# The low parts of two of every expert's twelve weight chunks move from VectorE to GpSimd

## The chip, the core and the metric

The kernel runs on one core of a Trainium2 chip. The metric is device time in microseconds (us). Before the change three runs took 3057.0, 3067.05 and 3070.22 us, median 3067.05 us. A core has five engines that work beside each other, each through its own list of instructions in order: TensorE (PE: matmuls; its weight loads are PEld), VectorE (DVE), ScalarE (ACT), GpSimd (POOL), and SyncE (SP), which here only starts DMA transfers. They wait for each other through semaphores.

## The reference

One step of a two-layer backbone on 128 context tokens and 512 latent tokens of width 1024. Each layer mixes tokens (mLSTM, short convolution, neighbourhood attention) and then runs an expert-choice feed-forward block, which is all that matters here:

```
N_EXPERTS = 16;  MOE_FF = 1024;  cap = 2 * n_tok // N_EXPERTS      # 16 context + 64 latent tokens
aff = softmax(h @ w_router)
gate, idx = lax.top_k(swapaxes(aff, 1, 2), cap)                    # each expert picks its tokens
xg = h[idx]                                                        # gathered tokens
a = einsum('becd,edf->becf', xg, w_gate)
u = einsum('becd,edf->becf', xg, w_up)
y = einsum('becf,efd->becd', silu(a) * u, w_down) * gate[..., None]
x = x + gt2 * scatter_add(y, idx)
```

Everything is float32. w_gate, w_up and w_down are 1024 x 1024 for each of 16 experts in each of two layers.

## The kernel before

**Splitting.** A float32 product is made of three faster ones: a weight w is split into a high part (w rounded to the type fp32r) and a low part (w minus the high part), the activations likewise, and PE adds high·high, high·low and low·high. So each weight that arrives by DMA needs two elementwise passes before PE can finish with it.

**Chunks.** An expert's weights come in twelve chunks of 1 MB, each a tile of 128 x 2048: chunks 0 to 7 are w_gate and w_up, in the order gate, gate, up, up for the first half of the hidden columns and again for the second, and chunks 8 to 11 are w_down. There are 384 chunks in the two layers. One chunk g goes through this line:

- SP (`load`, L643) starts its DMA into one of four slots of the tile `ring`, as soon as the low part of chunk g-4 has been made (semaphore `slot_used`). SP keeps the order of the chunks.
- ACT (`high`, L1497) copies the slot to one of three buffers of high parts (`w_hi` 0, `w_hi` 1, `w_third`) once the chunk has landed, PE has used the high part of chunk g-3, and the low part of chunk g-3 has been made.
- DVE (`low`, L2344) subtracts the high part from the slot into one of three buffers of low parts, once the high part is there and PE is done with chunk g-3. Both inputs are in SBUF. That frees the slot.
- PE does four matmuls high·high (L1370), four with the activations' low part (L1373), then waits for the weight's low part and does four with it (L1378).

**What else an expert holds.** DVE, ACT and PE run one expert after the other with this other work between the chunks. Experts come in quads: an expert's position is its number modulo 4. After chunk 5 and chunk 8 PE turns the activations (`turn_act`, L1343), which waits for DVE's `act_row` (L2369). ACT and DVE split the turned rows; DVE's half, `act_lo` (L2376), stands behind the low part of chunk 7 and of chunk 10 in DVE's list, and PE waits for it ahead of chunks 8 and 10. At positions 0 and 2 (but for expert 0) PE spreads the outputs of the two experts before back to the tokens (L1335, after chunks 2 to 6, eight steps in two PSUM banks), and DVE adds each step to x (`add_latent`, L2335, in its list behind the low parts of chunks 4 to 8). Step n of the spread waits for the addition of step n-2. At position 3 DVE makes the tables that pick the next quad's tokens behind the low part of chunk 3 (`picks`, L2308 and L2309), and PE gathers those tokens after chunks 8 to 11; the last expert of a layer has neither.

**GpSimd.** During token mixing GpSimd makes high and low parts of the weights there (`split`, L698 and L700, same 128 x 2048 tiles). Ahead of the experts it makes five small low parts (L790); then it has nothing to do until the next layer's first weights.

Of the kernel before, what the change touches and what calls it, by code (L numbers as in the profile page):

```python
# [14 lines left out]
F32 = mybir.dt.float32  # L15
F32R = mybir.dt.float32r
ALU = mybir.AluOpType
# [65 lines left out]
EXP_CHUNKS = 12  # L83
FFN_CHUNKS = NE * EXP_CHUNKS
NW = 3
# [15 lines left out]
def ring_slot(l, q):  # L101

    return (l * RING_LAYER + q) % NSLOT
# [38 lines left out]
def step_program(nc, xT, cond, const, prm, rowp, biasT, ckT, cv, c0, w_if, ada_w, w_in, w_pa, w_pb, w_pc,  # L142
                 w_o, w_router, w_gate, w_up, w_down, yT, new_k, new_v, new_cn, new_m, nv_dram, x_dram):
    with ExitStack() as ctx:
        def sb(name, shape, dtype=F32):
            return ctx.enter_context(nc.sbuf_tensor(name, shape, dtype))

        def signal(name, per_layer, unit=1):
            return Signal(ctx.enter_context(nc.semaphore(name)), per_layer, unit)

        def semaphore(name):
            return ctx.enter_context(nc.semaphore(name))
# [3 lines left out]
        ring = sb("ring", [P, NSLOT, CHUNK])  # L156
# [186 lines left out]
        w_his = [w_hi[:, 0, :], w_hi[:, 1, :], w_third[:, 0, :]]  # L343
        w_los = [w_lo[:, 0, :], w_lo[:, 1, :], w_third[:, 1, :]]
# [3 lines left out]
        slot_used = [semaphore(f"slot{s}_used") for s in range(NSLOT)]  # L348
# [124 lines left out]
        ff_hi_ready = signal("ff_hi_ready", FFN_CHUNKS)  # L473
# [10 lines left out]
        pool_passed = semaphore("pool_passed")  # L484
# [68 lines left out]
        def split_used(l, si):  # L553

            return filled(l, ends[SPLITS[si]])
# [43 lines left out]
        def ff_slot(l, g):  # L599

            return ring_slot(l, R_EXP + g)
# [9 lines left out]
        def last_split(b):  # L611

            return MIX_SPLITS - 1 - (MIX_SPLITS - 1 - b) % 2

        def ff_hi_free(l, g):

            if g < 2:
                return split_used(l, last_split(g))
            return ff_hi_used[g % NW].at(l, g // NW)

        def ff_lo_free(l, g):

            if g < 2:
                return split_used(l, last_split(g))
            return ff_done[g % NW].at(l, g // NW)
# [60 lines left out]
        def _(pool):  # L686
# [18 lines left out]
            for l in range(DEPTH):  # L705
# [82 lines left out]
                for t in range(NTILE):  # L788
                    pool.wait_ge(*tok_copied.at(l, 2 * t + 2))
                    pool.tensor_tensor(tok_lo[:, t, :], h_tok[:, t, :], tok_hi[:, t, :].bitcast(F32),  # L790
                                       ALU.subtract).then_inc(tok_low.sem, 1)
                pool.wait_ge(*newk_out.at(l, 1))
            pool.wait_ge(*layer_x.at(DEPTH - 1, 1))
            pool.dma_start(yT.rearrange("(k p) t -> p k t", p=P), x[:, :, :]).then_inc(stored, 16)  # L794
# [672 lines left out]
        def _(act):  # L1467
# [22 lines left out]
            def high(l, g):  # L1490

                act.wait_ge(*ff_landed(l, g))
                if g != 2 or l:
                    act.wait_ge(*ff_hi_free(l, g))
                if g >= NW:
                    act.wait_ge(*ff_lo_ready(l, g - NW))
                act.activation(w_his[g % NW], ring[:, ff_slot(l, g), :], ACT.Copy).then_inc(ff_hi_ready.sem, 1)  # L1497
# [368 lines left out]
        def _(dve):  # L1866
# [471 lines left out]
            def low(l, g):  # L2338

                dve.wait_ge(*ff_hi_ready.at(l, g + 1))  # L2340
                if g != 2 or l:
                    dve.wait_ge(*ff_lo_free(l, g))
                s = ff_slot(l, g)
                dve.tensor_tensor(w_los[g % NW], ring[:, s, :], w_his[g % NW].bitcast(F32),  # L2344
                                  ALU.subtract).then_inc(slot_used[s], 1)

            def expert(l, e):
                quad, i = e // 4, e % 4
                for c in range(EXP_CHUNKS):
                    if EXP_CHUNKS * e + c >= NW:  # L2350
                        low(l, EXP_CHUNKS * e + c)
                    if e and c < 2:
                        output_lows(l, e - 1, c)
# [55 lines left out]
            for l in range(DEPTH):  # L2409
# [69 lines left out]
                for e in range(NE):  # L2479
                    expert(l, e)  # L2480
# [106 lines left out]
```

## Time and profile before

| | |
|---|---|
| median of three runs | 3067.05 us |
| the profiled execution's own time | 3066.96 us |
| its span | 3065.2 us |
| PE busy | 2902.5 us, 95% |
| DVE busy | 1787.0 us, 58% |
| ACT busy | 1370.4 us, 45% |
| POOL busy | 544.6 us, 18% |
| low parts of the experts on DVE (L2344) | 384 in two groups, 584.1 + 293.1 us |

How to read it: the shares are means over stages that are bound by different engines. The 32 experts run from 942 to 1571 us and from 2415 to 3043 us of the span, and in these stretches PE is busy nearly without a break while POOL has nothing. A busy PE there means that a wait for weights or activations becomes time only when it is longer than the lead that the other engines have on PE. In the rows below, a timeline row is: start us, us, engine, line, operation, output<-inputs, shape, count, and in brackets the engine's idle time before it with what ended it. A row of a stretch is: stretch, its length, and the busy time (with the count) of PE, PEld, DVE, ACT and POOL, then the granted clock of TensorE (1.00 is full), the busy share of the DMA engines, and GB/s.

### The profile page before, as it was taken

How to read it: one execution, taken by the hardware profiler on the slowest of the kernel's cores; microseconds unless marked ns; L12 is line 12 of the kernel's file. 1: busy time of each engine (PE TensorE's matmuls, PEld its weight loads, DVE VectorE, ACT ScalarE, POOL GpSimd, SP SyncE). 2: the span in 40 equal slices, each digit the busy share in tenths (PEclk: the TensorE clock that was granted, in tenths of full speed). 3: DMA queues.
4: the chain of work that ended last, by engine and by line, in shares of the span. 5: the costliest groups of instructions: out<-in, count | busy, mean ns of one | idle time of the engine just before them, and what ended most of it. 6: DMA issues, size and time to landing. Idle time of an engine off the chain costs nothing.

```text
span 3065.2 us, 41344 instructions
## 1 busy us (share of the span) xinstructions
PE 2902.5 (95%) x17186; PEld 2361.0 (77%) x17186; DVE 1787.0 (58%) x2039; ACT 1370.4 (45%) x1759; POOL 544.6 (18%) x215
## 2 busy tenths in 40 slices
PE   3999899999989999999989999999999899999998
PEld 2969888888886666767669698899998667666665
DVE  3651334224427989898976513451242798989797
ACT  2153331111127777776761433301110777777775
POOL 2414223213220000000024143232332100000000
PEclk7989999999999999999999899999999999999999
DMA  8523446466526979897985234422343498989896
GB/s 247 98 28 69 97 93 176 151 169 175 157 84 236 341 275 350 280 343 275 345 267 97 28 69 91 91 47 46 79 83 117 154 347 288 349 276 346 284 336 233
DMA packets 333691, 583.84 MB, mean 190 GB/s; under 512 B 14208, under 2 KB 98176, under 8 KB 333376
## 3 DMA queue, kind: packets, MB, share of 16 engines
q1 hardware_dynamic: 291312, 500.21, 54.7%
q10 hardware_dynamic: 33888, 60.04, 6.0%
q0 software_dynamic: 8304, 20.95, 2.1%
q8 instruction: 136, 2.23, 0.3%
q14 instruction: 51, 0.42, 0.0%
HBM read 567.49 MB, written 9.45 MB: 188 GB/s over the span
## 4 chain that ended last, share of the span: by engine, by line
PE 83%; DMA 6%; DVE 4%; issue 2%; ACT 2%; SPq 1%; POOL 1%; DVEq 1%; POOLq 0%; ACTq 0%
PE ps L862 26%; PE ps L1370 10%; PE ps L1373 10%; PE ps L1378 10%; PE ps L826 6%; PE ps L906 3%; DMA ring<-w_down 2%; DMA arena<-ada_w 2%; PE ps L1287 2%; PE ps L1139 2%; PE ps L1120 1%; DMA arena<-nv_copy 1%; PE ps L1037 1%; PE ps L930 1%; DVE w_lo L2344 1%
## 5 line engine op out<-in xcount | busy, mean ns | idle before, releaser
L2344 DVE TENSOR_TENSOR w_lo<-ring,w_hi 128x2048 fp32r<-128x2048 f32 x256 | 584.1, 2288 | 100.3 <-ACT w_hi L1497 99.5
L1497 ACT ACTIVATE w_hi<-ring 128x2048 fp32r<-128x2048 f32 x256 | 486.4, 1909 | 72.7 <-DMA ring<-w_up 24.1
L862 PE MATMUL ps<-h_hi,w_hi 128*128 128x320 f32 x1632 | 509.6, 312 | 2.6 <-DVE arena L2105 2.0
L862 PE MATMUL ps<-h_lo,w_hi 128*128 128x320 f32 x1632 | 506.5, 310 | 0.0
L862 PE MATMUL ps<-h_hi,w_lo 128*128 128x320 f32 x1632 | 506.5, 310 | 0.0
L698 POOL CAST w_hi<-ring 128x2048 fp32r<-128x2048 f32 (+1 forms) x74 | 141.4, 1911 | 1432.8 <-PE ps L1378 644.5
L700 POOL TENSOR_TENSOR w_lo<-ring,w_hi 128x2048 fp32r<-128x2048 f32 (+1 forms) x74 | 344.9, 4661 | 76.4 <-issue 75.4
L1560 ACT ACTIVATE arena<-ps,par 128x640 f32<-128x640 f32 x80 | 63.4, 795 | 570.4 <-PE ps L862 541.9
L862 PEld LDWEIGHTS ps<-h_hi,w_hi 128*128 128x128 f32 x1632 | 308.5, 189 | 8.9 <-issue 6.1
L2344 DVE TENSOR_TENSOR w_third<-ring,w_third 128x2048 fp32r<-128x2048 f32 x128 | 293.1, 2290 | 34.8 <-ACT w_third L1497 33.8
L862 PEld LDWEIGHTS ps<-h_lo,w_hi 128*128 128x128 f32 x1632 | 308.4, 189 | 0.0
L862 PEld LDWEIGHTS ps<-h_hi,w_lo 128*128 128x128 f32 x1632 | 308.3, 189 | 0.0
L1497 ACT ACTIVATE w_third<-ring 128x2048 fp32r<-128x2048 f32 x128 | 244.7, 1911 | 35.4 <-DMA ring<-w_gate 22.1
L2204 DVE TENSOR_TENSOR arena<-ps,arena 128x640 f32<-128x640 f32 x48 | 39.6, 825 | 366.1 <-PE ps L826 366.1
L1370 PE MATMUL ps<-w_hi,xg_hi 128*80 128x512 f32 x768 | 215.7, 403 | 0.0
L1373 PE MATMUL ps<-w_hi,xg_lo 128*80 128x512 f32 x768 | 213.7, 401 | 0.0
L1378 PE MATMUL ps<-w_lo,xg_hi 128*80 128x512 f32 x768 | 210.8, 397 | 0.0
L1373 PEld LDWEIGHTS ps<-w_hi,xg_lo 128*80 128x80 f32 x768 | 116.1, 151 | 66.2 <-issue 4.2
L1378 PEld LDWEIGHTS ps<-w_lo,xg_hi 128*80 128x80 f32 x768 | 115.2, 150 | 65.6 <-issue 3.0
L1370 PEld LDWEIGHTS ps<-w_hi,xg_hi 128*80 128x80 f32 x768 | 111.3, 150 | 54.5 <-issue 1.6
L826 PE MATMUL ps<-arena_r,ring_r 128*128 128x320 f32 x384 | 119.6, 312 | 0.0
L794 POOL DMA_DIRECT2D yT<-x x1 | 1.0, 966 | 657.7 <-DVEq L2486 657.7
(334 smaller groups left out, 5490.8 us busy)
## 6 DMA issues: line engine op xcount, KB each, us to landing
ring<-w_gate SPq DMA_DIRECT2D x128, 1024.0 KB, 5.6
ring<-w_up SPq DMA_DIRECT2D x128, 1024.0 KB, 6.1
ring<-w_down SPq DMA_DIRECT2D x128, 1024.0 KB, 6.8
ring<-w_in SPq DMA_DIRECT2D x64, 1024.0 KB, 13.3
arena<-ada_w ACTq DMA_DIRECT2D x40, 1024.0 KB, 7.0
arena<-ada_w SPq DMA_DIRECT2D x8, 1024.0 KB, 16.3
arena<-biasT ACTq DMA_DIRECT2D x16, 512.0 KB, 8.7
ring<-w_o SPq DMA_DIRECT2D x8, 1024.0 KB, 11.7
```

The lines of the kernel that those rows point to most:

```text
L698: pool.tensor_copy(w_hi[:, b, 0:n], ring[:, s, 0:n]).then_inc(hi_ready, 1)
L700: pool.tensor_tensor(w_lo[:, b, 0:n], ring[:, s, 0:n], w_hi[:, b, 0:n].bitcast(F32), ALU.subtract).then_inc(slot_used[s], 1)
L826: last = pe.matmul(ps[:, bank(u) + half, 0:HALF], w, y[:, k, at], start=(k == 0 and part == 0), stop=(k == KB - 1 and part == 2))
L862: last = pe.matmul(ps[:, bank(u) + half, 0:HALF], w[:, k, f0:f0 + P], a[:, k, at], start=(k == 0 and part == 0), stop=(k == KD - 1 and par ...
L906: last = pe.matmul(ps[:, bank(u0 + t), j * CC:(j + 1) * CC], a[:, k, at], w[:, k, :], start=(k == 0 and part == 0), stop=(k == KD - 1 and ...
L1139: last = pe.matmul(ps[:, 7, 0:HALF], w[:, k, f], a[:, k, at], start=(k == 0 and n == 0), stop=(k == KD - 1 and n == 2))
L1370: pe.matmul(ps[0:CAP, b, :], a_hi[:, 4 * kh + k, :], hi[:, k, :], start=(kh == 0 and k == 0), stop=False)
L1373: last = pe.matmul(ps[0:CAP, b, :], a_lo[:, 4 * kh + k, :], hi[:, k, :], start=False, stop=False)
L1378: last = pe.matmul(ps[0:CAP, b, :], a_hi[:, 4 * kh + k, :], lo[:, k, :], start=False, stop=(kh == 1 and k == 3))
L1497: act.activation(w_his[g % NW], ring[:, ff_slot(l, g), :], ACT.Copy).then_inc(ff_hi_ready.sem, 1)
L1560: return act.activation(cols(out), pair_ps(u), func, bias=bias, scale=scale)\
L2344: dve.tensor_tensor(w_los[g % NW], ring[:, s, :], w_his[g % NW].bitcast(F32), ALU.subtract).then_inc(slot_used[s], 1)
```

## The change

For chunk 3 and chunk 9 of each expert (the fourth and the tenth) the low part leaves DVE's list and enters GpSimd's, behind its five small low parts. GpSimd takes the 32 of a layer in order. Each waits for the same two things as on DVE: the chunk's high part and PE's being done with chunk g-3. It writes the same buffer and frees the same slot.

```diff
+        def on_pool(g):
+            return g % EXP_CHUNKS in (3, 9)
@@ block.gpsimd, at the end of each layer, behind tok_lo
+                for g in range(FFN_CHUNKS):
+                    if on_pool(g):
+                        s = ff_slot(l, g)
+                        pool.wait_ge(*ff_hi_ready.at(l, g + 1))
+                        pool.wait_ge(*ff_lo_free(l, g))
+                        pool.sem_inc(pool_passed, 1)
+                        pool.tensor_tensor(w_los[g % NW], ring[:, s, :], w_his[g % NW].bitcast(F32),
+                                           ALU.subtract).then_inc(slot_used[s], 1)
@@ block.vector, expert(l, e)
-                    if EXP_CHUNKS * e + c >= NW:
+                    if EXP_CHUNKS * e + c >= NW and not on_pool(c):
                         low(l, EXP_CHUNKS * e + c)
```

GpSimd's list where the first layer's experts run, before (a row names line, operation, output<-inputs, shape and the semaphores waited for; `ff_hi_ready` is a chunk's high part, `ff_done` PE's being done with a buffer):

```order
101 L700 TENSOR_TENSOR w_lo<-ring,w_hi 128x2048
102 L790 TENSOR_TENSOR tok_lo<-arena,tok_hi 128x1024 [waits tok_copied] x5
103 L698 CAST w_hi<-ring 128x2048 [waits slot3_landed,ff_done1,newk_out,ff_done0]
104 L700 TENSOR_TENSOR w_lo<-ring,w_hi 128x2048
105 L698 CAST w_hi<-ring 128x2048 [waits slot0_landed]
```

The same place now:

```order
101 L704 TENSOR_TENSOR w_lo<-ring,w_hi 128x2048
102 L794 TENSOR_TENSOR tok_lo<-arena,tok_hi 128x1024 [waits tok_copied] x5
103 L802 TENSOR_TENSOR w_lo<-ring,w_hi 128x2048 [waits ff_hi_ready,ff_done0] x32
104 L702 CAST w_hi<-ring 128x2048 [waits slot3_landed,ff_done1,newk_out,ff_done0]
105 L704 TENSOR_TENSOR w_lo<-ring,w_hi 128x2048
```

Thirty-two low parts stand between the small ones and the next layer's first weight; all use buffer 0 of the high and low parts, since 3 and 9 are multiples of 3.

DVE's list in expert 1, a position 1, from chunk 7's `act_lo` to chunk 11, before (L2344 is a chunk's low part, L2369 `act_row`, L2376 `act_lo`):

```order
586 L2376 TENSOR_TENSOR act_lo<-ps,act_hi 128x320 [waits actT_hi]
587 L2344 TENSOR_TENSOR w_third<-ring,w_third 128x2048 [waits ff_done2,ff_hi_ready]
588 L2344 TENSOR_TENSOR w_lo<-ring,w_hi 128x2048 [waits ff_done0,ff_hi_ready]
589 L2369 SCALAR_TENSOR_TENSOR act_row<-ps,arena_rest,rstd 80x512 [waits silu_ready]
590 L2344 TENSOR_TENSOR w_lo<-ring,w_hi 128x2048 [waits ff_done1,ff_hi_ready]
591 L2376 TENSOR_TENSOR act_lo<-ps,act_hi 128x320 [waits actT_hi]
592 L2344 TENSOR_TENSOR w_third<-ring,w_third 128x2048 [waits ff_done2,ff_hi_ready]
```

The same place now (all lines of DVE stand 12 further down):

```order
583 L2388 TENSOR_TENSOR act_lo<-ps,act_hi 128x320 [waits actT_hi]
584 L2356 TENSOR_TENSOR w_third<-ring,w_third 128x2048 [waits ff_done2,ff_hi_ready]
585 L2381 SCALAR_TENSOR_TENSOR act_row<-ps,arena_rest,rstd 80x512 [waits silu_ready]
586 L2356 TENSOR_TENSOR w_lo<-ring,w_hi 128x2048 [waits ff_done1,ff_hi_ready]
587 L2388 TENSOR_TENSOR act_lo<-ps,act_hi 128x320 [waits actT_hi]
588 L2356 TENSOR_TENSOR w_third<-ring,w_third 128x2048 [waits ff_done2,ff_hi_ready]
```

The low part of chunk 9 is gone from the front of `act_row`; `act_lo` still stands behind the low part of chunk 10.

DVE's list in expert 2, a position 2, chunks 2 to 5, before (L2335 is `add_latent`):

```order
597 L2344 TENSOR_TENSOR w_third<-ring,w_third 128x2048 [waits ff_done2,ff_hi_ready]
598 L2344 TENSOR_TENSOR w_lo<-ring,w_hi 128x2048 [waits ff_done0,ff_hi_ready]
599 L2344 TENSOR_TENSOR w_lo<-ring,w_hi 128x2048 [waits ff_done1,ff_hi_ready]
600 L2335 SCALAR_TENSOR_TENSOR x<-ps,mod,x 128x512 [waits spread_ps] x2
601 L2344 TENSOR_TENSOR w_third<-ring,w_third 128x2048 [waits ff_done2,ff_hi_ready]
602 L2335 SCALAR_TENSOR_TENSOR x<-ps,mod,x 128x512 [waits spread_ps]
```

The same place now:

```order
593 L2356 TENSOR_TENSOR w_third<-ring,w_third 128x2048 [waits ff_done2,ff_hi_ready]
594 L2356 TENSOR_TENSOR w_lo<-ring,w_hi 128x2048 [waits ff_done1,ff_hi_ready]
595 L2347 SCALAR_TENSOR_TENSOR x<-ps,mod,x 128x512 [waits spread_ps] x2
596 L2356 TENSOR_TENSOR w_third<-ring,w_third 128x2048 [waits ff_done2,ff_hi_ready]
597 L2347 SCALAR_TENSOR_TENSOR x<-ps,mod,x 128x512 [waits spread_ps]
```

The low part of chunk 3 is gone, and the first two additions stand behind the low part of chunk 4 as before.

## Rows read from the trace of the kernel before

**Rows 1.** Stretches of experts 8, 9, 10 and 11 (positions 0 to 3).

```profile
1257.80:1302.10 44.30, 44.30 (x231) 30.56 (x230) 38.17 (x37) 28.26 (x26) 0.00 (x0) 0.96 0.75 258
1302.10:1337.30 35.20, 34.30 (x154) 21.93 (x153) 30.63 (x18) 26.70 (x22) 0.00 (x0) 1.00 1.00 354
1337.30:1375.30 38.00, 38.00 (x173) 25.29 (x172) 35.63 (x26) 27.11 (x22) 0.00 (x0) 1.00 0.96 338
1375.30:1419.10 43.80, 43.32 (x233) 31.10 (x232) 35.34 (x27) 35.60 (x41) 0.00 (x0) 1.00 0.89 313
```

**Rows 2.** PE's waits inside experts: us in total, times, longest us.

```profile
PE ps L1343 <- DVE act_row L2369: 7.0, 7, 1.9
```

**Rows 3.** Page: the low part on DVE, and a DVE operation with a PSUM input.

```profile
L2344 DVE TENSOR_TENSOR w_lo<-ring,w_hi 128x2048 fp32r<-128x2048 f32 x256 | 584.1, 2288 | 100.3 <-ACT w_hi L1497 99.5
...
L2204 DVE TENSOR_TENSOR arena<-ps,arena 128x640 f32<-128x640 f32 x48 | 39.6, 825 | 366.1 <-PE ps L826 366.1
```

**Rows 4.** Timeline: POOL's low part beside DVE subtractions and additions with two SBUF inputs.

```profile
693.70 4.64 POOL L700 TENSOR_TENSOR w_lo<-ring,w_hi 128x2048 fp32r<-128x2048 f32 x1 [0.16 <-issue]
...
693.74 5.28 DVE L2208 TENSOR_TENSOR arena<-arena 128x640 f32<-128x640 f32 x1
...
2250.11 4.67 POOL L700 TENSOR_TENSOR w_lo<-ring,w_hi 128x2048 fp32r<-128x2048 f32 x1 [0.16 <-issue]
...
2250.38 5.09 DVE L2213 TENSOR_TENSOR merged_lo<-arena,merged_hi 128x640 fp32r<-128x640 f32 x1
```

**Rows 5.** Timeline of expert 9 (position 1): chunks 2 and 3, then 9 and 10.

```profile
1305.50 1.90 ACT L1497 ACTIVATE w_hi<-ring 128x2048 fp32r<-128x2048 f32 x1
1305.62 2.29 DVE L2344 TENSOR_TENSOR w_third<-ring,w_third 128x2048 fp32r<-128x2048 f32 x1
...
1312.32 0.39 PE L1378 MATMUL ps<-w_lo,xg_hi 128*80 128x512 f32 x1
...
1323.54 1.92 ACT L1497 ACTIVATE w_hi<-ring 128x2048 fp32r<-128x2048 f32 x1 [0.80 <-DMA ring<-w_down]
...
1330.56 0.48 DVE L2376 TENSOR_TENSOR act_lo<-ps,act_hi 128x320 fp32r<-128x320 f32 x1
...
1331.64 0.48 PE L1370 MATMUL ps<-w_hi,act_hi 128*80 128x512 f32 x1
```

**Rows 6.** Timeline of expert 10 (position 2): chunks 2 to 4 and the spread.

```profile
1340.93 3.70 ACT L1497 ACTIVATE w_hi<-ring 128x2048 fp32r<-128x2048 f32 x2
1341.05 2.29 DVE L2344 TENSOR_TENSOR w_third<-ring,w_third 128x2048 fp32r<-128x2048 f32 x1 [0.16 <-ACT w_third L1497]
...
1347.67 1.40 DVE L2335 SCALAR_TENSOR_TENSOR x<-ps,mod,x 128x512 f32<-128x512 f32 x2
...
1349.32 0.40 PE L1335 MATMUL ps<-scat_s,y_hi 128*128 128x512 f32 x1
```

**Rows 7.** Timeline of expert 11 (position 3): chunks 2 to 4 and the picks.

```profile
1378.95 3.70 ACT L1497 ACTIVATE w_hi<-ring 128x2048 fp32r<-128x2048 f32 x2
1379.08 2.29 DVE L2344 TENSOR_TENSOR w_third<-ring,w_third 128x2048 fp32r<-128x2048 f32 x1 [0.29 <-ACT w_third L1497]
...
1383.49 1.22 DVE L2308 TENSOR_TENSOR pick_s<-cst,arena_rest 128x1024 fp32r<-128x1024 f32 x1
1384.62 0.29 DVE L2309 TENSOR_TENSOR pick_p<-cst,arena_rest 128x128 fp32r<-128x128 f32 x1
...
1385.48 0.39 PE L1378 MATMUL ps<-w_lo,xg_hi 128*80 128x512 f32 x1
...
1388.26 0.39 PE L1378 MATMUL ps<-w_lo,xg_hi 128*80 128x512 f32 x1
```

**Rows 8.** Timeline of expert 8 (position 0): chunks 8, 9 and 10.

```profile
1286.16 1.90 ACT L1497 ACTIVATE w_hi<-ring 128x2048 fp32r<-128x2048 f32 x1
1286.29 2.29 DVE L2344 TENSOR_TENSOR w_third<-ring,w_third 128x2048 fp32r<-128x2048 f32 x1 [0.30 <-ACT w_third L1497]
...
1296.49 0.48 PE L1370 MATMUL ps<-w_hi,act_hi 128*80 128x512 f32 x1
```

## The prediction

> **What bounds the kernel now.** I read the page's shares first, then the busy times of single experts, then what PE waits for, then the timeline of four experts in a row. In the stretches of experts 8 to 11 PE is busy 159.9 of 161.3 us, DVE 139.8, ACT 117.7, GpSimd 0 [rows 1]. So PE sets the time of an expert, and DVE is busy but not late: inside the 32 experts PE's waits that last come to 7.0 us, in seven places, all for DVE's `act_row` [rows 2]. Taking work from DVE can return those 7.0 us and no more. What the change can cost is read from the leads: how long before PE's need a low part, an `act_lo` or an `add_latent` is ready now, and how much later it will be.
>
> **What a low part costs on GpSimd, and what it does to DVE.** On DVE it takes 2.29 us (584.1 us over 256) [rows 3]. GpSimd makes the same operation on the same shape during token mixing, in 4.64 and 4.67 us [rows 4]; I take 4.64. So each of the 64 is 2.35 us longer, and DVE is spared 64 x 2.29 = 147 us, which is on no path but the 7.0 us.
>
> The larger cost is beside it. At 693.74 DVE starts an addition of 128 x 640 with both inputs in SBUF, 0.04 us after GpSimd's low part, and takes 5.28 us; at 2250.38 DVE starts a subtraction of a high part, the very form of a low part, and takes 5.09 us [rows 4]. The same shape with one input in PSUM takes 825 ns in the mean of all 48 [rows 3]. Both long ones end 0.6 to 0.8 us after GpSimd does (699.02 against 698.34, 2255.47 against 2254.78), that is, their own run time later. So such a DVE operation does not run slower beside GpSimd's low part: it waits until that is over. DVE's low parts have both inputs in SBUF, and so have `picks`; `act_row`, `act_lo` and `add_latent` read PSUM and can run, but they stand in DVE's list behind a low part. The bounds for a DVE low part that meets one of GpSimd's are thus 0 and 4.64 us of delay; I take the full wait, since the row at 2250.38 has the same form. In the other direction GpSimd waits until a DVE low part that is running is done.
>
> The Trainium skill, SBUF — State Buffer, section "Who interferes with whom", says the same as a rule: a VectorE operation with two inputs in SBUF and a GpSimd operation that reads SBUF exclude each other for a whole instruction. By that rule the sum below stands; the trace agrees with the 5.28 and 5.09 us.
>
> **Chunk by chunk.** I work out each position from its expert, with the end of one operation as the start of the next, and ask when PE gets what it now gets in time.
>
> Position 1, expert 9. DVE's low part of chunk 2 ends at 1305.62 + 2.29 = 1307.91; the high part of chunk 3 is ready at 1305.50 + 1.90 = 1307.40. GpSimd runs from 1307.91 to 1312.55. PE wants this low part at 1312.32 [rows 5]: 0.23 us late. In chunk 9 the high part ends at 1323.54 + 1.92 = 1325.46, and GpSimd runs to 1330.10. The low part of chunk 10 has been ready to start before that (now `act_lo`, behind it, starts at 1330.56, so it began 2.2 to 2.3 us earlier, at 1328.3), waits until 1330.10 and ends at 1332.39; `act_lo` (0.48) ends at 1332.87, and PE, which needs it for chunk 10, started that at 1331.64 [rows 5]: 1.23 us late. This holds the 0.23 in it, since both count from the old times. DMA comes on top: the high part of chunk 9 waited for its landing [rows 5], the DMA engines are 1.00 busy in this expert [rows 1], and the slot of chunk 3 is freed 2.35 us later (1312.55 against 1307.91 + 2.29). The landing of chunk 9 is late by between 0 and 2.35 us. I take 0.8: six chunks lie between, and the neighbours' DMA shares of 0.75 to 0.96 leave room to catch up. Together 2.0 us, bounds 1.23 and 3.58, in 8 experts (e = 1, 5, 9, 13 of two layers): 16.0 us.
>
> Position 2, expert 10. Chunk 2's low part ends at 1341.05 + 2.29 = 1343.34. Chunk 3's high part is the first of the two that take 3.70 us from 1340.93, so it is earlier. GpSimd runs to 1347.98, while the high part of chunk 4 is ready at 1344.63. DVE's low part of chunk 4 ends at 1350.27, and the first `add_latent` behind it (half of 1.40) at 1350.97. PE's third spread step, which needs that addition, started at 1349.32 [rows 6]: 1.65 us late. Bounds 1.65, and 4.0 with the DMA term (share 0.96). I take 1.65; 8 experts: 13.2 us. For chunk 9 it is as at position 0, next.
>
> Position 0, expert 8. Chunk 9's high part ends at 1288.06, the low part of chunk 8 at 1288.58. GpSimd runs to 1293.22, the low part of chunk 10 to 1295.51, `act_lo` to 1295.99; PE starts chunk 10 at 1296.49 [rows 8]. The cover is the longer expert (44.3 us against 35.2, rows 1) and 0.50 us of it are left: cost 0, and 0.5 us more delay would show. Chunk 3 has the longer lead of the two.
>
> Position 3, expert 11. Chunk 2's low part ends at 1379.08 + 2.29 = 1381.37; GpSimd is ready then, and so are DVE's `picks` (from 1383.49 to 1384.62 + 0.29 = 1384.91, 1.42 us), which move up behind chunk 2. If GpSimd goes first it ends at 1386.01, `picks` at 1387.43, the low part of chunk 4 at 1389.72, and PE wants this one at 1388.26: 1.46 us late. If `picks` go first GpSimd ends at 1381.37 + 1.42 + 4.64 = 1387.43, and PE wants its result at 1385.48: 1.95 us late [rows 7]. I take the middle, 1.7. In chunks 8 to 11 the gathers cover the rest. 6 experts: 10.2 us. The last expert of a layer has neither picks nor gathers and runs like position 1; no row here shows it, and I take the same 2.0: 4.0 us for two.
>
> **Returned.** With chunk 9's low part gone from its front, `act_row` starts up to 2.29 us earlier, more than the longest of the seven waits (1.9) [rows 2]. The 0.90 us of expert 9 (35.20 - 34.30, rows 1) do not come back, since there chunk 10's start is set by `act_lo`. Bounds 0 and 7.0; I take 5.
>
> **Sum.** 16.0 + 13.2 + 0 + 10.2 + 4.0 - 5 = 38.4 us. On the profiled execution, 3066.96 us (span 3065.2 and 1.8 around it; the median of the runs is 3067.05, the same), this gives 3105 us, 1.3% slower. With all lower bounds it is 8 x 1.23 + 13.2 + 6 x 1.46 + 2 x 1.23 - 7.0 = 27.3, 3094 us; with all upper ones 8 x 3.58 + 8 x 4.0 + 6 x 1.95 + 2 x 3.58 = 79.5, 3146 us.
>
> **Rivals.**
>
> A, not slower: the two engines run side by side. If a DVE low part stays at 2.29 us while GpSimd works, GpSimd's result comes 4.64 us after the high part. At position 3 this is 0.03 us after PE's need (1385.48 less the end of the high part, about 1380.85, is 4.63), at position 1 in time (1325.46 + 4.64 is before PE's old chunk 10; 1307.40 + 4.64 = 1312.04 before 1312.32). Nothing is lost and 7.0 us return: 3060 us. For it speaks that GpSimd is idle and DVE the second most busy engine; against it the two rows of 5 us. It is decided by the length of DVE's low parts for chunks 4 and 10. The Trainium skill, Perfetto Trace Analysis, section "Optimizing Scalar/DVE Operations", says that moving work from a saturated VectorE, even to GpSimd, may make sense, and adds that the shared read port may spoil it; the first half would be this rival, and no run here yet shows it.
>
> B, DMA takes over. Where each of the two late slots keeps the DMA engines idle for 2.35 us and nothing is caught up, positions 1 and 2, at shares of 1.00 and 0.96, lose it in full. That is the sum of the upper bounds, 3146 us. For it speaks 354 GB/s at a share of 1.00; against it that positions 0 and 3 have 0.75 and 0.89, so that four slots fill again. It would be seen as ACT waiting for landings of chunks 7 to 9.
>
> C, the clock. If PE's new waits make the granted clock fall as it does somewhere in expert 8 (0.96 over 44.3 us), each expert loses 4% of some 38 us, 1.5 us, 49 in all: 3154 us. Against it: expert 9 has a wait of 0.90 us now and the clock stays at 1.00 [rows 1].
>
> **How the numbers follow.** The forecast 3105 has 0.75, A 0.08, B 0.13, C 0.04. The likeliest case's own range is 3094 to 3146; hand-overs between engines that I counted as nothing and the 5 us returned can shift it either way. The range 3082 to 3142 leaves out A, C and the ends of B. A measurement of this kernel tells about 0.5%, 15 us, from no change: A lies within that, and so does a twentieth of the forecast, where leads turn out longer than in the four experts read. Slower 0.86, the same 0.12, faster 0.02.
>
> **What would show it.** GpSimd's new group: 64 of about 4.6 us, some longer by the rest of a DVE low part. DVE's low parts: 320, those of chunks 4 and 10 about 6 to 7 us in the record, so that the mean rises from 2.29 to around 3. PE's waits: `act_row` gone, and in its place waits for `act_lo` at position 1 (chunk 10), for `add_latent` at position 2 (the spread behind chunk 3), for the low parts of chunks 3 or 4 at position 3; position 0 as before. Experts of position 1 from 35.2 to about 37 us. The token mixing stages unchanged. I am wrong if DVE's mean stays near 2.29 (then A), or if the experts grow by ACT's waits for landings (then B).

## The result and the profile after

The changed kernel takes 3104.11 us (median of four runs, 3101.0 to 3107.74); the kernel before, beside it, 3068.12. The ratio is 1.0137, 95% interval 1.0115 to 1.0159. The kernel is slower: the medians lie 36 us apart, the ratio alone would be 42 us. The forecast was 3105 us. Line numbers move a little from run to run, since each edit shifts them.

The page's groups for the low parts, DVE's two and GpSimd's new one, answer to [rows 3]:

```profile
L2356 DVE TENSOR_TENSOR w_lo<-ring,w_hi 128x2048 fp32r<-128x2048 f32 x192 | 518.3, 2705 | 165.6 <-ACT w_hi L1509 165.6
L802 POOL TENSOR_TENSOR w_lo<-ring,w_hi 128x2048 fp32r<-128x2048 f32 x64 | 308.1, 4815 | 1008.3 <-ACT w_hi L1509 1008.3
...
L2356 DVE TENSOR_TENSOR w_third<-ring,w_third 128x2048 fp32r<-128x2048 f32 x128 | 292.5, 2285 | 22.1 <-ACT w_third L1509 20.6
```

The 64 low parts on GpSimd take 4.82 us in the mean. Chunks 2, 5, 8 and 11 (`w_third`) keep their 2.29 us; the other group on DVE, chunks 0, 1, 4, 6, 7 and 10, rises to a mean of 2.71, since chunks 4 and 10 now wait for GpSimd. The same four experts as in [rows 1], by their stretches:

```profile
1263.96:1308.31 44.35, 44.35 (x232) 30.51 (x231) 35.01 (x35) 28.28 (x26) 9.58 (x2) 0.96 0.75 255
1308.31:1344.05 35.74, 34.50 (x155) 21.86 (x153) 29.99 (x16) 27.00 (x22) 9.43 (x2) 1.00 0.97 344
1344.05:1384.00 39.95, 38.61 (x174) 25.08 (x173) 34.14 (x24) 27.36 (x22) 10.07 (x2) 1.00 0.91 319
1384.00:1428.34 44.34, 43.59 (x234) 30.97 (x232) 37.09 (x25) 35.65 (x41) 9.43 (x2) 1.00 0.88 319
```

Positions 1, 2 and 3 are longer, by 0.5, 1.95 and 0.5 us, position 0 is not. What PE waits for between 935 and 3085 us (total, times, longest), to be held against [rows 2]:

```profile
PE ps L1382 <- DVE act_lo L2388: 13.0, 10, 1.4
PE ps L1347 <- DVE x L2347: 12.2, 9, 2.0
PE ps L1390 <- POOL w_lo L802: 8.8, 17, 1.2
...
PE ps L1390 <- DVE w_lo L2356: 2.9, 6, 0.5
```

The 7.0 us for `act_row` are gone but for 0.3 us. In their place stand waits for `act_lo` (10.2 of the 13.0 us at position 1, the rest in the last expert of each layer), for `add_latent` and for the low parts. Of the 12.2 us for `add_latent` 10.3 lie inside the eight experts of position 2, where there was none before; the rest follows a layer's last expert, where the kernel before waits too (4.2 us).

The timelines show how each comes about. Expert 9, to be read against [rows 5]: the low parts of chunks 2, 3 and 4, then those of chunks 9 and 10, `act_lo`, and PE's start of chunk 10:

```profile
1311.79 2.29 DVE L2356 TENSOR_TENSOR w_third<-ring,w_third 128x2048 fp32r<-128x2048 f32 x1
...
1313.77 4.82 POOL L802 TENSOR_TENSOR w_lo<-ring,w_hi 128x2048 fp32r<-128x2048 f32 x1 [14.55 <-ACT w_hi L1509]
...
1315.40 5.33 DVE L2356 TENSOR_TENSOR w_lo<-ring,w_hi 128x2048 fp32r<-128x2048 f32 x1 [1.31 <-ACT w_hi L1509]
...
1331.16 4.62 POOL L802 TENSOR_TENSOR w_lo<-ring,w_hi 128x2048 fp32r<-128x2048 f32 x1 [12.58 <-ACT w_hi L1509]
...
1334.56 3.37 DVE L2356 TENSOR_TENSOR w_lo<-ring,w_hi 128x2048 fp32r<-128x2048 f32 x1 [1.97 <-ACT w_hi L1509]
...
1337.86 0.48 DVE L2388 TENSOR_TENSOR act_lo<-ps,act_hi 128x320 fp32r<-128x320 f32 x1
...
1338.39 1.15 PE L1382 MATMUL ps<-w_hi,act_hi 128*80 128x512 f32 x4 [1.24 <-DVE act_lo L2388]
```

DVE's low part of chunk 4 takes 5.33 us in the record. It ends at 1320.73, 2.14 us after GpSimd's (1318.59): it waited and then ran. So did that of chunk 10, 3.37 us, which ends at 1337.93 against 1335.78. This holds in the whole trace: 56 low parts of DVE start during one of GpSimd's, their records last from 2.3 to 5.3 us, and all 56 end 2.15 us after GpSimd's. `act_lo` stands behind the low part of chunk 10, and PE waits 1.24 us.

Expert 10, against [rows 6]: GpSimd's low part of chunk 3, DVE's of chunk 4, the first additions, and the spread step that waits for them:

```profile
1349.77 4.81 POOL L802 TENSOR_TENSOR w_lo<-ring,w_hi 128x2048 fp32r<-128x2048 f32 x1 [13.98 <-ACT w_hi L1509]
...
1352.07 4.67 DVE L2356 TENSOR_TENSOR w_lo<-ring,w_hi 128x2048 fp32r<-128x2048 f32 x1 [1.98 <-ACT w_hi L1509]
...
1356.66 1.40 DVE L2347 SCALAR_TENSOR_TENSOR x<-ps,mod,x 128x512 f32<-128x512 f32 x2
...
1357.45 0.50 PE L1347 MATMUL ps<-scat_s,y_hi 128*128 128x512 f32 x1 [1.23 <-DVE x L2347]
```

Expert 11, against [rows 7]: GpSimd goes first, and `picks`, which take 1.22 us before, take 5.66:

```profile
1389.72 4.82 POOL L802 TENSOR_TENSOR w_lo<-ring,w_hi 128x2048 fp32r<-128x2048 f32 x1 [14.69 <-ACT w_hi L1509]
1389.96 5.66 DVE L2320 TENSOR_TENSOR pick_s<-cst,arena_rest 128x1024 fp32r<-128x1024 f32 x1
...
1395.74 2.28 DVE L2356 TENSOR_TENSOR w_lo<-ring,w_hi 128x2048 fp32r<-128x2048 f32 x1
```

**Where the 36 us are.** I measure each expert from its first matmul to the next expert's first. Summed over all 32 the experts grew by 38.6 us; the rest of the kernel is 2 us shorter in span. Each kernel has one profiled execution, so small entries can be chance: executions of the kernel before, beside one of the runs below, took between 3053 and 3075 us. Split by what the record shows (gaps between PE's matmuls; half the length of stretches at a granted clock of 0.50; what is left):

| position | prediction (with what returns) | measured | gaps | clock | left |
|---|---|---|---|---|---|
| 0 | 0 | -5.2 | +0.3 | -6.8 | +1.3 |
| 1 | 16.0 less a part of the 5 returned | +21.5 | +14.1 | +3.4 | +4.1 |
| 2 | 13.2 | +15.5 | +11.5 | 0 | +4.1 |
| 3 | 14.2 less the other part | +6.7 | +3.7 | 0 | +3.1 |
| sum | 38.4 | +38.6 | +29.5 | -3.4 | +12.5 |

About half of what is left belongs to the same waits: matmuls start every 0.23 us and last 0.39 in the record, so the first 0.16 us of a wait leave no gap, and the experts hold 41 such waits where there were 7 (34 x 0.16 = 5.4 us). Where the other half lies is open.

### The profile page after: what moved, and what is told of

Its sections match the earlier page's. It is cut to its first block, busy times and chain, and to the rows that moved or that the text cites. A ratio compares the mean times of both kernels' runs of the same rounds, so it can differ in the third digit from the quotient of the medians.

```text
span 3101.7 us, 41344 instructions
## 1 busy us (share of the span) xinstructions
PE 2913.5 (94%) x17186; PEld 2356.4 (76%) x17186; DVE 1748.5 (56%) x1975; ACT 1371.7 (44%) x1759; POOL 852.9 (27%) x279
## 4 chain that ended last, share of the span: by engine, by line
PE 71%; DMA 9%; DVE 8%; issue 5%; ACT 4%; POOL 1%; SPq 1%; DVEq 1%; POOLq 0%; ACTq 0%
PE ps L874 26%; PE ps L1382 6%; PE ps L1390 6%; PE ps L1385 6%; PE ps L838 5%; PE ps L918 3%; DMA ring<-w_gate 3%; DVE w_lo L2356 3%; DMA ring<-w_down 2%; ACT w_hi L1509 2%; PE ps L1299 2%; DMA arena<-ada_w 2%; PE ps L1151 2%; DVE w_third L2356 1%; PE ps L1132 1%
## 5 line engine op out<-in xcount | busy, mean ns | idle before, releaser
L2356 DVE TENSOR_TENSOR w_lo<-ring,w_hi 128x2048 fp32r<-128x2048 f32 x192 | 518.3, 2705 | 165.6 <-ACT w_hi L1509 165.6
L802 POOL TENSOR_TENSOR w_lo<-ring,w_hi 128x2048 fp32r<-128x2048 f32 x64 | 308.1, 4815 | 1008.3 <-ACT w_hi L1509 1008.3
L2356 DVE TENSOR_TENSOR w_third<-ring,w_third 128x2048 fp32r<-128x2048 f32 x128 | 292.5, 2285 | 22.1 <-ACT w_third L1509 20.6
## 6 DMA issues: line engine op xcount, KB each, us to landing
ring<-w_o SPq DMA_DIRECT2D x8, 1024.0 KB, 12.2
```

The source lines that it names most:

```text
L802: pool.tensor_tensor(w_los[g % NW], ring[:, s, :], w_his[g % NW].bitcast(F32), ALU.subtract).then_inc(slot_used[s], 1)
```

## The experiments

Ratios are to the kernel before, run on the same chip beside it. "Experts" is the change of the summed expert time of the profiled run, one execution, which need not be a typical one: that of the mended order was the fastest of its four (3086.28 us, median 3095.20), that of one fill lay 9 us under its median, those of position 0 alone and of the writing run were the slowest of ten.

| run | ratio, 95% interval | experts, us | positions 0, 1, 2, 3 |
|---|---|---|---|
| only chunk 3 moved | 1.0109 (1.0078 to 1.0139) | +30.9 | -2.9, +8.1, +15.5, +10.2 |
| only chunk 9 moved | 1.0028 (1.0007 to 1.0050) | +5.5 | -4.3, +12.5, +0.8, -3.6 |
| GpSimd reads beside DVE | 1.0724 (1.0693 to 1.0755) | +209.9 | +40.5, +56.6, +73.0, +39.9 |
| GpSimd only writes | 1.0012 (0.9993 to 1.0030) | +1.2 | -2.1, -0.6, +3.1, +0.8 |
| position 0 alone | 1.0012 (0.9991 to 1.0033) | +8.7 | -2.5, +6.8, +1.0, +3.4 |
| change in a mended order | 1.0100 (1.0067 to 1.0133) | +24.7 | -0.3, +10.6, +12.9, +1.5 |
| slots late by two fills | 1.0118 (1.0082 to 1.0153) | +33.4 | -3.2, +17.7, +1.4, +17.6 |
| slots late by one fill | 1.0028 (1.0008 to 1.0049) | +6.4 | -4.5, +3.6, +1.7, +5.6 |
| signal's detour alone | 0.9999 (0.9985 to 1.0013) | -1.8 | -1.7, -0.7, +1.4, -0.8 |
| slots late, `act_row` ahead | 1.0078 (1.0051 to 1.0105) | +27.0 | -6.4, +24.3, +6.3, +2.8 |
| the same, PE not told late | 1.0094 (1.0076 to 1.0112) | +19.1 | -7.9, +2.5, +24.3, +0.1 |
| `act_row` ahead, no GpSimd | 0.9982 (0.9965 to 0.9999) | -8.9 | -6.5, -2.4, +6.8, -6.9 |

**One chunk at a time.** Half of the change each:

```diff
-            return g % EXP_CHUNKS in (3, 9)
+            return g % EXP_CHUNKS in (3,)        # the other run: (9,)
```

> Only chunk 3 of each expert on GpSimd, chunk 9 back on VectorE. Theory (a VectorE low part waits out GpSimd's): position 2 loses what it lost with the whole change, 15 us, since the spread waits behind chunk 4; position 3 about 1 us each for the low parts of chunks 3 and 4, 6 to 10 us; position 1 only 0.2 to 0.4 us each; the waits for act_row stay in part. About +23 us, 3090 us (3080 to 3098), and the waits for act_lo of chunk 10 are gone. Rival 1 (GpSimd's low part is only longer, nobody waits for the other): within 3 us of before, 3067. Rival 2 (late slots, DMA): half of the loss of the whole change, 3086, but at positions 1 and 2 alike, as waits of ScalarE for landings.

> Only chunk 9 of each expert on GpSimd, chunk 3 back on VectorE. Theory: position 1 loses, by act_lo behind the low part of chunk 10, 1.2 to 2.5 us in each of 8 experts and in the 2 last ones: 12 to 22 us; positions 0 and 2 nothing; the waits for act_row (7 us) are gone, so +5 to +16 us, 3077 us in the middle (3070 to 3085); with only3 the two sum to the loss of the whole change, 36 us, within 6. Rival 1 (only longer): 3060. Rival 2 (DMA): 3086.

Chunk 3 alone makes all of position 2's loss and more than that of position 3, chunk 9 alone the larger part of position 1's. 30.9 and 5.5 us add to 36.4, against 38.6. The run with chunk 3 alone lost more than I expected (1.09% of 3059 us is 33 us, where I had 13 to 31), and position 1 lost 8.1 us in it, not some 2 to 3. PE's waits with chunk 3 alone, then with chunk 9 alone:

```profile
PE ps L1347 <- DVE x L2347: 15.2, 12, 2.0
PE ps L1355 <- DVE act_row L2381: 13.5, 14, 1.5
```

```profile
PE ps L1382 <- DVE act_lo L2388: 10.4, 10, 1.4
```

The page of chunk 9 is as the working had it. That of chunk 3 has a row that the working had not: with chunk 3 moved and chunk 9 left, waits for `act_row` double, from 7.0 to 13.5 us. These are the `act_row` after chunk 8, which stands behind the low part of chunk 9, and that one waits for a landing; what has changed ahead of it is that the slot of chunk 3 comes free later.

**Is it the exclusion?** GpSimd, at the moments when it would make its low parts, does work that nobody waits for; DVE makes all twelve low parts and frees the slots. In one run GpSimd subtracts two 128 x 2048 SBUF tiles, in the other it only writes, five fills of 128 x 1024. Both cuts stand behind the two waits of the change, and the shapes are shortened:

```diff
+                        pool.tensor_tensor(unread, tok_lo[:, 0:2, :], tok_hi[:, 0:2, :], ALU.subtract)
```

```diff
+                        for t in range(5):
+                            pool.memset(unread, 0.0)
+                            pool.drain()
```

> VectorE makes all twelve low parts as before; GpSimd makes, at the moments at which it would have made those of chunks 3 and 9, a subtraction of the same shape on two tiles in SBUF that nobody writes, and nobody waits for it or reads it. So no low part is made by a slower engine, no wait is added, and only the two engines' meeting is left. Theory: VectorE's low parts behind it wait up to 4.6 us, at least as often as with the whole change: 3095 to 3150 us. Rival 1 (the loss is GpSimd's longer low part): 3067, and VectorE's low parts stay at 2.29 us.

> As unread, but GpSimd fills a tile of 128 x 1024 five times in place of the subtraction: it writes SBUF and reads nothing. Theory (the two engines exclude each other where both read SBUF, VectorE with two inputs): no VectorE low part is longer, 3067 within 6 us. Rival (any work of GpSimd on SBUF stops VectorE): VectorE's low parts of chunks 4 and 10 grow by up to the length of the fills, as in unread.

The timeline of the reading run (DVE's row holds two low parts, which take 4.58 us alone), then the pages of the reading run and of the writing one:

```profile
1366.42 4.82 POOL L798 TENSOR_TENSOR cst<-tok_lo,tok_hi 128x2048 bf16<-128x2048 f32 x1 [18.95 <-ACT w_hi L1506]
1366.66 8.93 DVE L2353 TENSOR_TENSOR w_lo<-ring,w_hi 128x2048 fp32r<-128x2048 f32 x2
```

```profile
L2353 DVE TENSOR_TENSOR w_lo<-ring,w_hi 128x2048 fp32r<-128x2048 f32 x256 | 827.2, 3244 | 88.4 <-ACT w_hi L1506 88.1
L798 POOL TENSOR_TENSOR cst<-tok_lo,tok_hi 128x2048 bf16<-128x2048 f32 x64 | 341.1, 5330 | 1140.8 <-ACT w_hi L1506 1140.8
```

```profile
L2353 DVE TENSOR_TENSOR w_lo<-ring,w_hi 128x2048 fp32r<-128x2048 f32 x256 | 583.8, 2288 | 98.8 <-ACT w_hi L1506 98.3
L799 POOL MEMSET cst<- 128x1024 f32 x320 | 305.9, 956 | 977.8 <-ACT w_hi L1506 946.9
```

306 us of fills leave DVE's low parts at 2288 ns (181 of the 384 overlap a fill, and none takes more than 2.30 us) and the time as it was; 341 us of subtractions bring them to 3244 ns. So it is GpSimd's reading that stops DVE, with no data passed between the two; other operations on GpSimd were not tried. The Trainium skill, SBUF — State Buffer, section "Who interferes with whom", makes this distinction between reading and writing; both runs agree with it. The size was far above what I expected. Here both engines do the full work, one after the other. A GpSimd subtraction that starts free takes about 4.6 us, as in the changed kernel; the rest of the mean of 5.33 is its waiting for DVE. So DVE's list is as long as before and stands still twice for 4.6 us. With the DVE times of [rows 1] that is 47.4, 39.8, 44.8 and 44.5 us at positions 0 to 3, at each position more than the expert took (44.3, 35.2, 38.0 and 43.8). The experts of this run take 48.0, 41.4, 47.3 and 46.7 us in the mean. So this run fits one bound by DVE's list with its halts, and its 7.2% are no price of the change.

**The change at position 0 alone, and in a mended order.** First `on_pool` is limited to experts 0, 4, 8, 12; then the whole change stays, and DVE's list is put right around it: `act_lo` ahead of the low part of chunk 10, the first two `add_latent` ahead of that of chunk 4, `picks` behind it. The cuts show the main lines.

```diff
+            return g % EXP_CHUNKS in (3, 9) and g // EXP_CHUNKS % 4 == 0
```

```diff
+                    if c == 10:
+                        act_low(1)
+                    if e and i % 2 == 0 and c == 4:
+                        for dt in SPREADS[2]:
+                            add_latent(l, e // 2 - 1, dt)
```

> The whole change in the experts of position 0 only (8 of 32, those with the longest time for the same twelve chunks). Theory: the lead covers it, ratio 0.999 to 1.001, although VectorE's low parts wait there too. Rival (each low part on GpSimd costs the same wherever it stands): a quarter of the loss, +9 us, 1.003.

> The whole change, with three things moved ahead on VectorE: act_lo of chunk 10 ahead of that chunk's low part, the first two add_latent ahead of the low part of chunk 4, and picks behind the low part of chunk 4. Each then stands ahead of the low part that waits for GpSimd. Theory: positions 1 and 2 lose only what comes late by itself, 0.2 to 1.3 us per expert at position 1, nothing at 2, 0.3 to 1 us at 3, and the 7 us of act_row are returned: within 8 us of before (ratio 0.998 to 1.003). If the loss lies in slots, DMA or GpSimd's own length it stays: 1.008 to 1.013.

Position 0 costs nothing that can be measured (1.0012, and the interval holds 1), as in the prediction. Its profiled run was the slowest of ten, so the +8.7 us of the experts say little. The mended order was to remove the cost and did not: 1.0100, which I had given to rivals. The waits for `act_lo` went, those for `add_latent` inside the experts fell from 10.3 to 1.0 us, and those for GpSimd's low parts rose from 8.8 us to this:

```profile
PE ps L1390 <- POOL w_lo L802: 14.9, 24, 1.2
```

With the operations behind DVE's low parts out of the way, PE waits for GpSimd's low parts themselves, and at positions 1 and 2 chunks 3 to 11 land 1.2 to 2.7 us later than before. So what stands behind DVE's blocked low parts is not the whole cause.

**Late slots alone.** DVE makes all twelve low parts on time and GpSimd touches nothing that DVE uses; but for chunks 3 and 9 DVE signals to GpSimd, and GpSimd passes on the signal that frees the slot, after two fills, one fill or none. By the same signal PE and ACT learn that these low parts are made, so they learn it late too:

```diff
+                    pool.wait_ge(*tok_low.at(l, NTILE + n + 1))      # DVE's low part is done
+                    for t in range(2):                               # 1 and 0 in the other two runs
+                        pool.memset(unread, 0.0)
+                        pool.drain()
+                    pool.sem_inc(slot_used[ff_slot(l, g)], 1)
```

> VectorE makes all twelve low parts as before, but for chunks 3 and 9 it hands them over through GpSimd, which fills a small tile twice (2 x 0.95 us, and some tenths around) ahead of the signal: PE, ScalarE and the slot get these two low parts some 2.3 us later, as with the whole change, and the two engines never exclude each other, since a fill reads nothing. Theory (the loss is the waiting of VectorE): only what position 1 loses by later slots and by 0.23 us at chunk 3, about 1 us in each of 8 experts as in only3: +3 to +12 us on before (ratio 1.001 to 1.004), and VectorE's low parts stay at 2.29 us. Rivals 1 and 2 (GpSimd's longer low part, or late slots and DMA, make the loss): most of the whole change's, +25 to +36 us (1.008 to 1.012).

> As the run with two fills, but with one fill of 0.95 us between the end of DVE's low part and the freeing of the slot, so some 1.2 us late instead of 2.1. Theory: nothing is caught up, each late slot makes the landings behind it late by about as much, and the cost grows with the delay: ratio 1.003 to 1.007, waits for act_row between 10 and 18 us. Rival 1: there is room to catch up for 1 us, as I assumed in part in the prediction: 0.999 to 1.002. Rival 2: any delay breaks the order of transfers: 1.009 to 1.013.

> DVE makes all twelve low parts; for chunks 3 and 9 the signal that frees the ring slot is passed on by GpSimd, which does nothing else (the two 0.95 us fills of the run before are gone). Theory: the 33 us of that run came from the 2.1 us by which the slots were freed later, so the mere detour of the signal (some 0.2 us each) costs little: ratio to the kernel before 1.000 to 1.003, PE's waits for act_row about 7 us as before. Rival: what cost time was the detour itself (SP waiting for another engine's signal): 1.008 to 1.013.

This was my miss: with two fills, 1.0118, nearly the whole loss, where I had expected a few tenths of a per cent. The detour itself costs nothing (0.9999). One fill costs 0.28%, just under the 0.3 to 0.7% that I expected. The step between 1.1 and 2.1 us of delay is steep. With two fills PE waits almost only for `act_row`, where 7.0 us were there before (for the late signal itself it waits 0.5 us):

```profile
PE ps L1351 <- DVE act_row L2378: 24.2, 14, 2.3
```

Expert 11 of that run shows the way there: the fills behind the low part of chunk 3, the load into its slot (SP), then late in the expert the high and low part of chunk 9, `act_row` and PE:

```profile
1386.58 2.29 DVE L2353 TENSOR_TENSOR w_lo<-ring,w_hi 128x2048 fp32r<-128x2048 f32 x1
...
1388.92 2.02 POOL L797 MEMSET cst<- 128x1024 f32 x2 [16.12 <-DVE w_lo L2353]
...
1391.02 0.37 SPq L644 DMA_DIRECT2D ring<-w_up  x1
...
1404.11 1.92 ACT L1505 ACTIVATE w_hi<-ring 128x2048 fp32r<-128x2048 f32 x1 [0.80 <-DMA ring<-w_down]
...
1406.06 2.29 DVE L2353 TENSOR_TENSOR w_lo<-ring,w_hi 128x2048 fp32r<-128x2048 f32 x1 [0.42 <-ACT w_hi L1505]
...
1408.27 0.74 DVE L2378 SCALAR_TENSOR_TENSOR act_row<-ps,arena_rest,rstd 80x512 f32<-80x512 f32 x1
...
1409.07 0.79 PE L1351 MATMUL ps<-cst,act_row 80*128 80x80 f32 x4 [2.08 <-DVE act_row L2378]
```

The load starts 2.15 us after DVE is done (1391.02 - 1388.87; before it was 0.03). Chunks 1 to 9 land late at this position (0.9 to 1.9 us in the mean), `act_row` stands behind a low part that waits for chunk 9, and PE waits 2.08 us. How much later chunk 4 lands, counted from its expert's first matmul, against before (mean of a position, us):

| | load into chunk 3's slot later by | position 1 | 2 | 3 |
|---|---|---|---|---|
| detour alone | 0.1 | 0.0 | +0.3 | +0.3 |
| one fill | 1.1 to 1.3 | +0.9 | +0.6 | +1.5 |
| two fills | 2.1 to 2.3 | +1.7 | +0.4 | +1.6 |
| the change | 2.3 to 2.4 | +1.1 | -0.2 | +1.1 |

With the fills most of a delay is still there in experts of positions 1 and 3. Position 2 seems to catch up, but its experts also start later, since PE waited in position 1; where PE does not wait there, chunk 4 lands 3.6 us later at position 2 (below).

**Do late landings cost only through `act_row`?** The run with two fills, and at positions 1 and 3 `act_row` ahead of the low part of chunk 9, `act_lo` ahead of that of chunk 10; the same order also without GpSimd:

```diff
+                    early = i % 2 == 1 and c in (9, 10)
-                    if EXP_CHUNKS * e + c >= NW:
+                    if EXP_CHUNKS * e + c >= NW and not early:
                         low(l, EXP_CHUNKS * e + c)
...
+                    if early:                      # behind act_row and act_lo
+                        low(l, EXP_CHUNKS * e + c)
```

> The run with two fills (slots of chunks 3 and 9 freed some 2.1 us late, no work moved), and beside it at positions 1 and 3 DVE does act_row ahead of the low part of chunk 9 and act_lo ahead of that of chunk 10. Theory: late landings reach PE only through act_row, which stands behind a low part that waits for a landing; with act_row ahead the 24 us of waits for it go and the half-clock stretches behind them too: ratio to the kernel before 0.999 to 1.004, no waits for act_row. Rival: the landings are late enough that PE waits for the high and low parts of chunks 7 to 9 themselves: 1.006 to 1.012, with waits for low parts or high parts of 10 us and more.

> As the run before it (slots of chunks 3 and 9 freed some 2.1 us late through GpSimd, act_row and act_lo moved ahead at positions 1 and 3), but PE and ACT take the low parts of chunks 3 and 9 from DVE's own signal: only the load into the slot is late, where in the run before PE also got the low part of chunk 9 by the late signal (18.8 us of waits, nearly all at position 1). Theory: these waits and the half-clock stretches behind them go, and late landings cost little once act_row doesn't stand behind a low part that waits for one: ratio to the kernel before 0.998 to 1.004. Rival: landings that are late by 1.5 to 2 us reach PE through the high and low parts of chunks 7 to 9 themselves: 1.006 to 1.011, with 10 us or more of waits for these.

> No low part on GpSimd. At positions 1 and 3 act_row stands ahead of the low part of chunk 9 and act_lo ahead of that of chunk 10 on VectorE. This is what the change could have returned, without its price. Theory: PE's waits for act_row (7.0 us in seven places) go: ratio 0.9977, 3060 us where before is 3067. Rival: the low parts that are pushed back become the wait, 1.000.

The first run told less than it should: PE takes a low part by the very signal that frees the slot, so it got that of chunk 9 two us late (18.8 us of waits, 15.6 of them at position 1). The second run takes that out: PE and ACT go by DVE's own signal, and only the load is late. Then `act_row` (2.9 us) and the low parts are no longer waited for much, positions 1 and 3 lose nothing (+2.5, +0.1), and still it is 1.0094. The loss has moved to position 2 (+24.3), where 11.0 us of these waits lie; the others follow a layer's last expert, as before:

```profile
PE ps L1345 <- DVE x L2345: 15.3, 12, 2.3
```

Expert 10 there: the high parts of chunks 3 and 4, each waiting for its landing, the low parts of the two behind them, `add_latent`, and PE:

```profile
1352.09 1.92 ACT L1507 ACTIVATE w_hi<-ring 128x2048 fp32r<-128x2048 f32 x1 [0.79 <-DMA ring<-w_up]
...
1354.04 2.29 DVE L2355 TENSOR_TENSOR w_lo<-ring,w_hi 128x2048 fp32r<-128x2048 f32 x1 [0.42 <-ACT w_hi L1507]
...
1354.80 1.92 ACT L1507 ACTIVATE w_hi<-ring 128x2048 fp32r<-128x2048 f32 x1 [0.79 <-DMA ring<-w_gate]
...
1356.75 2.29 DVE L2355 TENSOR_TENSOR w_lo<-ring,w_hi 128x2048 fp32r<-128x2048 f32 x1 [0.42 <-ACT w_hi L1507]
...
1358.96 1.41 DVE L2345 SCALAR_TENSOR_TENSOR x<-ps,mod,x 128x512 f32<-128x512 f32 x2
...
1359.76 0.51 PE L1345 MATMUL ps<-scat_s,y_hi 128*128 128x512 f32 x1 [1.25 <-DVE x L2345]
```

Chunk 4 lands 3.6 us later than before in the mean of position 2. PE no longer loses time in position 1, but the transfers have not caught up, and the delay is paid in the next expert. My theory, that it goes through `act_row` alone, fell; the rival had the size, though not the place.

Without GpSimd the same order is the one version that beats both kernels: 3053.65 against 3059.84 us, 0.9982 (0.9965 to 0.9999). The interval only just leaves out 1. PE no longer waits for `act_row` there; 3.2 us of new waits for `add_latent` at position 2 take a part of it back.

## Why the prediction was right, and where it was not

- **What bounds the kernel** held: PE sets the time, the spared DVE work was worth the 7.0 us for `act_row`, and all but 0.3 of it came back (5 taken).
- **The exclusion** is shown: by DVE's low parts of 3.4 to 5.3 us in the new kernel, and by the reading and the writing run. A low part on GpSimd is as long as taken: the 19 that start free are recorded with 4.58 to 4.64 us. The others start in the record 0.3 to 0.8 us before a DVE low part ends and last 4.8 to 5.3 us, their own wait included, which makes the mean of 4.82. DVE's blocked ones reach 5.34, not 6 to 7, since DVE's is often issued after GpSimd's start; the mean is (518.3 + 292.5) / 320 = 2.53, not about 3.
- **Position 2** (1.65 us each) came out at 1.94, by the mechanism named: the spread waits 1.23 us for an addition behind the low part of chunk 4. That chunk 3 makes it all is shown by the run with chunk 3 alone.
- **Position 3** was over-sized: GpSimd went first in all six experts with `picks`, so the 1.95 us case did not come. These six lost 1.1 us net of what `act_row` returned there (5.6), 6.7 gross against 10.2; the two last experts 5.6 against 4.0.
- **Position 1** is the term that was mis-sized most: 16.0 against 21.5 us, or 22.9 before the 1.4 that returned there. The step that failed is "six chunks lie between, and the neighbours' DMA shares of 0.75 to 0.96 leave room to catch up", 0.8 us. Chunk 9 lands 1.2 us later in the mean of this position, and ACT's waits for landings of w_down nearly double, before and after:

```profile
ACT w_hi L1497 <- DMA ring<-w_down: 17.5, 25, 1.9
```

```profile
ACT w_hi L1509 <- DMA ring<-w_down: 33.8, 32, 2.3
```

  0.4 us more in eight experts are 3.2 us. The run with chunk 9 alone fits this: chunk 9 lands 0.3 us later there, and position 1 loses 12.5 us. With the 1.4 us that returned put back and 1.7 us of half-clock stretches taken off, that is 12.2, or 1.5 in each expert, which is 1.23 + 0.3. Another 3.4 us are the clock: in two experts (17 and 25) PE's waits near chunk 10 were followed by such a stretch, here the middle one of three in expert 17.

```profile
2496.40:2499.80 3.40, 1.30 (x6) 0.69 (x6) 3.40 (x3) 2.81 (x3) 0.76 (x1) 1.00 0.80 255
2499.80:2503.20 3.40, 3.40 (x8) 2.05 (x9) 3.40 (x2) 1.30 (x1) 0.00 (x0) 0.50 1.05 399
2503.20:2506.60 3.40, 3.40 (x16) 2.16 (x15) 1.59 (x2) 2.17 (x3) 0.00 (x0) 1.00 1.04 385
```

  PE is busy for 1.30 of 3.40 us, then the granted clock is 0.50 (1.2 GHz) and PE does 8 matmuls where it does 16 in the next stretch of that length. That is rival C, in two places of 32. The 3.2 and the 3.4 together make 22.6 of the 22.9 us.
- **Position 0** did not stay as it was: -5.2 us, and it holds fewer such half-clock stretches (13.6 us against 27.2, half of the difference is 6.8). I had not counted this, and it may be chance: the run with the detour alone, which costs nothing, also holds fewer there (23.9), and so do all the others but the reading run.
- **Rival B** (DMA takes over) I put at 0.13, as an addition to the rest. Its sign is there in part: ACT's waits for landings in the experts rise from 72 to 117 us. The runs show that late slots alone, without exclusion, cost 1.2%. My reading, which no run shows by itself, is that in the changed kernel they mostly lie beside the exclusion's waits, and PE pays the one that ends last. The loss at position 2 is exclusion: chunk 4 lands no later there (-0.2), and 15.5 us are lost. What exclusion alone costs in the whole was not measured, since the reading run does far more of it.
- **The total** within 1 us is luck. Against the terms of the sum the runs gave +6.9 at position 1, +2.3 at 2, -1.9 at 3, -5.2 at 0, and 2.0 more returned: these cancel. In rival A, 1380.85 + 4.64 is 0.01 us after PE's need at position 3, not 0.03; nothing hangs on it.

Open: how the 36 us divide between the two causes, since each covers the other; and why one fill costs a quarter of what two do. A threshold would fit the leads that high and low parts have on PE at position 1 before (1.6 to 4.0 us in the mean of a chunk), but no run tells it apart from chance: with one fill the half-clock stretches come to 17.1 us, with two to 44.4, and the ten executions with one fill lie between 3061 and 3080 us.

## What to carry to other kernels

Before moving work from a busy engine that is not late, write down every lead that the slower engine eats: here the low part itself, whatever stands behind it in the old engine's list, and the buffer that it frees, which may be the start of a transfer. Leads are not independent terms to add: PE waits for what comes last, so mending one place moves the loss to the next. And an order by which no operation stands behind one that waits for a transfer (here `act_row` ahead of a low part) is worth trying alone; it gave 0.2% here (interval 0.01 to 0.35%) with no work moved.

## What the runs showed of the hardware

- Filling on GpSimd beside DVE's subtractions costs DVE nothing: 320 fills of 128 x 1024 float32, 0.956 us each, DVE's low parts at 2288 ns. Subtracting there, with two inputs in SBUF, blocks them for the whole operation: 3244 ns in the mean; in the changed kernel all 56 that start during one of GpSimd's end 2.15 us after it.
- A GpSimd low part that waits for DVE's shows its wait in its own record: in 35 of 64 it starts 0.32 us before DVE's ends (1313.77 against 1311.79 + 2.29 = 1314.08 in expert 9) and lasts 4.8 us, in nine 0.77 us before and lasts 5.3 us; one that starts free lasts 4.6 us.
- In the kernel before the fastest tenth of the experts' 1 MB loads land within 5.0 us of their issue, with 0.6 other loads under way in the mean; the slowest tenth take 7.6 us and more, with 1.6. With two slots of twelve freed 2.1 us later, chunk 4 lands 1.6 to 1.7 us later at positions 1 and 3.
- The half-clock stretches inside experts sum to 27.3 us before, 20.5 after, and 140 in the reading run. At half of the added length some 56 of that run's 210 us are the clock.
